# Attention stage of a two-layer hybrid encoder: Q/K and V tiles on semaphores of their own, requested as each buffer frees, and six gate products ahead of the first attention step

## The chip, the cores and the metric

The kernel runs on the 8 cores of one Trainium2 chip. Each core holds one of the 8 batch elements (2048 tokens, 1024 features), works on it alone, and exchanges nothing with the others. The metric is the device time in microseconds of the slowest core.

A core has five instruction streams that run in order, each by itself: TensorE (PE, with its weight loads as PEld), VectorE (DVE), ScalarE (ACT), GpSimd (POOL) and SyncE (SP). They meet only at semaphores. SP does nothing but wait and issue DMAs; POOL issues DMAs too, beside some arithmetic.

## The reference, cut to what matters

Layer 0 is a state-space and Mamba-2 mixer with a SwiGLU FFN and is not touched here. Layer 1 mixes tokens by two head groups, retention (4 heads) and gated linear attention (4 heads), multiplies each with a SiLU gate, projects, and runs a second SwiGLU FFN. The retention part of the reference, of which the other head group is a variant with a data-dependent decay and no mean:

```python
def step(state, inp):
    qc, kc, vc = inp
    inner = jnp.einsum('bhid,bhjd->bhij', qc, kc) * dmat
    out = (jnp.einsum('bhij,bhjv->bhiv', inner, vc)
           + jnp.einsum('bhid,bhdv->bhiv', qc, state) * q_decay)
    state = state * chunk_decay + jnp.einsum('bhjd,hj,bhjv->bhdv', kc, k_decay, vc)
    return state, out
...
o = ((o - mu) * lax.rsqrt(var + NORM_EPS)).reshape(bsz, seqlen, RET_VAL_W) * norm_g.astype(f32)
return (o * jax.nn.silu(g.astype(f32))).astype(q.dtype)
...
mix = jnp.concatenate([y_c, y_d], axis=-1) @ od_out_w[i]
h = h + mix
h = h + swiglu(hn, ffn_gate_w[layer], ffn_up_w[layer], ffn_down_w[layer])
```

## The kernel before, in words

Layer 1 has two stages with a barrier between them. The first (`qk_stream` beside half of `vg_stream`) makes Q, K, a transposed copy of K (`d_Kst`) and V, and stores them in device memory. The second, `mixer1_ffn1`, is the one that changes. Three streams of work are merged in it by an order that is written out ahead of time:

- **attention** (`attention_stream`): 16 chunks of 128 tokens, each once for the retention heads and once for the gated heads, so 32 passes j = 0 to 31. Pass j = 2c and j = 2c+1 belong to chunk c. A loop over i = 0 to 34 with five small steps k = 0 to 4 spreads each pass over three values of i, 175 steps in all. Scores of pass i are at k = 0 (PE, line 2379), their mask at k = 1 (DVE, 2455). The rest of pass j = i-1: output products at k = 1 (PE, 2393 and 2395, event `o_mm`), state products at k = 2 (PE, 2402, event `st_mm`), state update at k = 3 (DVE, 2465). Then for pass j = i-2: normalisation on POOL at k = 0 (2511 to 2525), the product with the gate tile `a_G` at k = 2 (DVE, 2489, written to `a_fin`, event `f_made`), transposes at k = 3 (PE, 2415), and the scaled copy to `a_yc` at k = 4 (DVE, 2496).
- **dense work**: first 64 gate products (`vg`, line 1871: 8 matmuls each into one of three PSUM banks, an activation on ACT at 1882 into one of four staging tiles, a store to `d_G` by SP at 1890), then `f_stream`: for each of four blocks of 512 tokens 16 units of output projection, a gap for the norm, 44 units of gate and up products (PE 1357, DVE 1426, ACT 1400) and 16 units of down projection (1370). Their weights come through POOL's DMA queue (line 1298), at most seven loads of 256 KB ahead of the product that uses them.
- **the final norm**, near the end.

`plan_of` makes the merged order: a list of 0 (one attention step) and 1 (one dense unit). `weave` plays this list once for each engine, so that every engine's instructions stand in it in the same relative order, SP's too. A generator runs its first part only when its first turn comes. For the first block the plan is `evenly(50, 64)`: 50 attention steps and 64 gate products, spread evenly, beginning with one gate product. In the FFN part the attention steps go at about one for two dense units.

SP's part of attention sets when tiles are requested. Q, K, Ks (the copy of K), V have two buffers each, chosen by the chunk's parity; G has four. `qkv(c)` issues the four loads Q, K, Ks, V of chunk c on one semaphore; from chunk 2 on it first waits for `st_mm` of pass 2c-3, the last reader of the buffers. `gates(j)` waits until the staging store of its gate columns has landed and until `f_made` of pass j-4, and loads G of pass j. The order in SP's stream is: `qkv(0)`; then at odd i = 2c-1, k = 0: `qkv(c)`; at every i, k = 4: `gates(i-1)`. So between the loads of chunk c and of chunk c+1 stand `gates(2c-2)` and `gates(2c-1)`. In the FFN part SP has no other work and is held back by its waits alone: the two gate loads are issued right behind the four loads of `qkv(c)`. On PE, the scores of an even pass wait for all four tiles.

Of the kernel before, what the change touches and what calls it, by code (L numbers as in the profile page):

```python
# [15 lines left out]
NT = L // 128  # L16
# [1208 lines left out]
def evenly(n_a, n_b):  # L1225

    return [w for _, w in sorted([((i + 0.5) / n_a, 0) for i in range(n_a)] + [((i + 0.5) / n_b, 1) for i in range(n_b)])]


def plan_of(n_mix, mix_of_block, gap_steps, lead=0):  # L1230

    plan, done = [], 0
    per = UNITS + gap_steps
    for b in range(NB):
        first = mix_of_block[b]
        if b == 0 and lead:
            plan += evenly(first, lead)
            done = first
        plan += [0] * (first - done)
        done = first  # L1240
        last = mix_of_block[b + 1] if b + 1 < NB else n_mix
        span = last - first
        head = min(4, span)
        for s in range(per):
            plan.append(1)
            want = first + (head * s // 20 if s < 20 else head + (s - 19) * (span - head) // (per - 20))
            plan += [0] * (want - done)
            done = want
    plan += [0] * (n_mix - done)
    return plan  # L1250
# [499 lines left out]
def mixer0_ffn0(C):  # L1750
# [19 lines left out]
    def mix_load(b, u):  # L1770
# [5 lines left out]
        if u == 20 and b + 1 < NB:  # L1776
# [4 lines left out]
    ffn_ = f_stream(C, 0, 12, "p_out0", mix_k, mix_ready, mix_load, f_buffers(C), C.psums("f_ps", 3, [128, 512], F32),  # L1781
                    lambda: None, lambda b: nc.vector.wait_ge(*h_in[b].at(0)))
    plan = plan_of((NT + 2) * 10, [(4 * b + 5) * 10 + 5 for b in range(NB)], 4)
    weave(C, [mix, ffn_], plan)
    C.release(m)
# [520 lines left out]
def attention_stream(C, yc):  # L2306

    nc, I, eblast = C.nc, C.I, C.eblast
    v, g, s, t_ = nc.vector, nc.gpsimd, nc.scalar, nc.tensor
    state = C.sbufs("a_st", 2, [128, 4, 256], F32)  # L2310
    state_bf = C.sbufs("a_stb", 2, [128, 4, 256], BF16)
    Qc = C.sbufs("a_Q", 2, [128, 8, 128], BF16)
    Kc = C.sbufs("a_K", 2, [128, 8, 128], BF16)
    Ksc = C.sbufs("a_Ks", 2, [128, 1024], BF16)
    Vc = C.sbufs("a_V", 2, [128, 2048], BF16)
# [9 lines left out]
    pA = C.X0[:].rearrange("p (h t) -> p h t", h=4)  # L2325
    pout, pstt = C.X12, C.X34
    tri_b = C.tri1[:, :].unsqueeze(1).to_broadcast([128, 4, 128])
    qkv_in, g_in = C.slots("a_qkv_in", 2), C.slots("a_g_in", 4)
    begun, at_mm, at_masked, o_mm, st_mm, o_out, st_new, st_cast, sq_done = C.events(
        "a_begun", "a_at_mm", "a_at_masked", "a_o_mm", "a_st_mm", "a_o_out", "a_st_new", "a_st_cast", "a_sq")  # L2330
    st_step, var_made, r_made, on_step, on_made, f_made, f_turned, y_out = C.events(
# [4 lines left out]
    def steps():  # L2336
        for i in range(N + 3):
            for k in range(5):
                yield i, k

    def sp():
        def qkv(c):
            tok = slice(c * 128, (c + 1) * 128)
            e = qkv_in[c % 2]
            if c >= 2:
                nc.sync.wait_ge(*st_mm.at(2 * (c - 2) + 1))
            nc.sync.dma_start(out=Qc[c % 2][:], in_=C.d_QsT[:, tok].rearrange("(k p) t -> p k t", p=128)).then_inc(*e.inc())
            nc.sync.dma_start(out=Kc[c % 2][:], in_=C.d_KsT[:, tok].rearrange("(k p) t -> p k t", p=128)).then_inc(*e.inc())
            nc.sync.dma_start(out=Ksc[c % 2][:], in_=C.d_Kst[tok, :]).then_inc(*e.inc())
            nc.sync.dma_start(out=Vc[c % 2][:], in_=C.d_V[tok, :]).then_inc(*e.inc())  # L2350

        def gates(j):
            c, mx = j // 2, j % 2
            if j >= 4:
                nc.sync.wait_ge(*f_made.at(j - 4))
            nc.sync.wait_ge(*C.vs_stored[c % 4].at(max(C.g_group[c // 4, 2 * mx], C.g_group[c // 4, 2 * mx + 1])))
            nc.sync.dma_start(out=Gc[j % 4][:], in_=C.d_G[c * 128:(c + 1) * 128, mx * 1024:(mx + 1) * 1024]).then_inc(*g_in[j % 4].inc())

        qkv(0)
        for i, k in steps():  # L2360
            c = (i + 1) // 2
            if i % 2 == 1 and k == 0 and c < NT:
                qkv(c)
            if 1 <= i <= N and k == 4:
                gates(i - 1)
            yield

    def pe():
        for i, k in steps():
            if i < N and k == 0:  # L2370
                c, mx = i // 2, i % 2
                if mx == 0:
                    t_.wait_ge(*qkv_in[c % 2].at(4 * (c // 2) + 3))
                if i >= 3:
                    t_.wait_ge(*y_out.at(i - 3))
                elif i > 0:
                    t_.wait_ge(*at_masked.at(i - 1))
                for h in range(4):
                    ins = t_.matmul(pA[:, h, :], Kc[c % 2][:, mx * 4 + h, :], Qc[c % 2][:, mx * 4 + h, :])
                ins.then_inc(*at_mm.inc())  # L2380
            j = i - 1
            if 0 <= j < N and k == 1:
                c, mx = j // 2, j % 2
                t_.wait_ge(*at_masked.at(j))
                if j > 0:
                    t_.wait_ge(*o_out.at(j - 1))
                if j >= 2:
                    t_.wait_ge(*st_cast.at(j - 2))
                else:
                    t_.wait_ge(*begun.at(4))  # L2390
                for h in range(4):
                    ov = pout[:, h // 2, (h % 2) * 256:(h % 2 + 1) * 256]
                    t_.matmul(ov, att[j % 2][:, h, :], Vc[c % 2][:, mx * 1024 + h * 256:mx * 1024 + (h + 1) * 256],
                              start=True, stop=False)
                    ins = t_.matmul(ov, Qc[c % 2][:, mx * 4 + h, :], state_bf[mx][:, h, :], start=False, stop=True)
                ins.then_inc(*o_mm.inc())
            if 0 <= j < N and k == 2:
                c, mx = j // 2, j % 2
                if j > 0:
                    t_.wait_ge(*st_new.at(4 * (j - 1) + 3))  # L2400
                for h in range(4):
                    ins = t_.matmul(pstt[:, h // 2, (h % 2) * 256:(h % 2 + 1) * 256],
                                    Ksc[c % 2][:, mx * 512 + h * 128:mx * 512 + (h + 1) * 128],
                                    Vc[c % 2][:, mx * 1024 + h * 256:mx * 1024 + (h + 1) * 256])
                ins.then_inc(*st_mm.inc())
            j = i - 2
            if 0 <= j < N and k == 3:
                t_.wait_ge(*f_made.at(j))
                if i < N:
                    t_.wait_ge(*at_masked.at(i))  # L2410
                elif j > 0:
                    t_.wait_ge(*y_out.at(j - 1))
                tr = C.X0[:].bitcast(BF16).rearrange("p (a t) -> p a t", a=8)
                for kk in range(8):
                    ins = t_.transpose(tr[:, kk, :], fin[:, kk * 128:(kk + 1) * 128], C.identb[:])
                ins.then_inc(*f_turned.inc())
            yield
# [84 lines left out]
    def pool():  # L2502
        g.wait_ge(*begun.at(4))
        for i, k in steps():
# [21 lines left out]
            yield  # L2526

    return {"pe": pe, "act": act, "dve": dve, "pool": pool, "sp": sp}


# [79 lines left out]
def mixer1_ffn1(C, vg, mem):  # L2610
# [16 lines left out]
    def ring_free():  # L2627
        nc.gpsimd.wait_ge(*C.vg_mm.at(127))

    mix = attention_stream(C, yc)  # L2630
    gates = vg(64, 128)
    ffn_ = f_stream(C, 1, 16, "p_out1", mix_k, mix_ready, mix_load, mem, C.P3, ring_free, lambda b: None)
# [5 lines left out]
    def dense(eng):  # L2638
# [5 lines left out]
        return run  # L2644

    plan = plan_of((2 * NT + 3) * 5, [(8 * b + 10) * 5 for b in range(NB)], 4, 64)
    last = 64 + (NB - 1) * (UNITS + 4)
    after = [last + i * 16 // 24 for i in range(24)] + [last + 18] + [last + 22 + i * 3 // 2 for i in range(24)]
# [71 lines left out]
```

## Time and profile before

| | us |
|---|---|
| median of 3 runs | 2526.56 |
| the 3 runs | 2427.86, 2526.56, 2643.44 |
| the profiled execution | 2439.7 |
| its span (core 1, the slowest) | 2438.3 |
| spans of all cores | 2395.0 to 2438.3 |
| attention stage with FFN, from the barrier to the last product of attention | about 1528 to 2249 |
| granted TensorE clock, mean of core 1 | 0.907 |

The span runs from the first to the last instruction of the slowest core; 1.4 us of the execution lie outside it. TensorE is busy for 2028.9 us of it (83%), VectorE 47%, ScalarE 34%, GpSimd 27%. Times in the rows are microseconds from the start of the span.

### The profile page before, as it was taken

To read this page: it belongs to the slowest core of one execution; us is meant where nothing else is said; L and a number is where in the kernel's file an instruction comes from. 1 tells how busy PE (TensorE), PEld (TensorE's weight loads), DVE (VectorE), ACT (ScalarE), POOL (GpSimd) and SP (SyncE) were. 2 spreads that over 40 slices of the span, in tenths; PEclk is the share of its full clock that TensorE was granted. 3 is DMA by queue.
4 is the path that set the end of the run, shared out by engine and by line. 5 is a ranking of instruction groups with operands and counts; after the bars stand their busy time and mean duration, and the time that the engine had idled before them with its cause. 6 is when DMAs were issued, how large, how long until landed. Compare 5 with 4: busy or idle time off the path is not lost.

```text
span 2438.3 us, 35374 instructions; the slowest of 8 cores (2395.0 to 2438.3 us)
## 1 busy us (share of the span) xinstructions
PE 2028.9 (83%) x11432; PEld 944.0 (39%) x11432; DVE 1155.1 (47%) x1751; ACT 817.5 (34%) x1229; POOL 669.1 (27%) x955
## 2 busy tenths in 40 slices
PE   2638778548998998989959999798889899899897
PEld 0324434213443443434424444344444344344333
DVE  6557787674545536422155333243444354353232
ACT  1216566423514514311041344343321231231411
POOL 0001011253533534422103300123343353353221
PEclk9769899758999999999979999899898899899899
DMA  6311222338898898988862652556799789698697
GB/s 146 70 26 36 49 58 67 100 111 142 146 175 134 154 163 141 138 125 121 130 109 69 139 123 75 131 146 145 132 169 160 127 161 189 122 168 136 106 203 147
DMA packets 239521, 304.11 MB, mean 125 GB/s; under 512 B 79856, under 2 KB 142960, under 8 KB 237680
## 3 DMA queue, kind: packets, MB, share of 16 engines
q0 software_dynamic: 97136, 188.33, 50.5%
q1 hardware_dynamic: 142208, 113.52, 15.7%
q8 instruction: 99, 1.62, 0.3%
q14 instruction: 78, 0.64, 0.1%
HBM read 438.02 MB, written 52.04 MB: 201 GB/s over the span
## 4 chain that ended last, share of the span: by engine, by line
PE 63%; DVE 7%; DMA 4%; ACT 3%; issue 3%; SPq 1%; POOL 1%; DVEq 0%; ACTq 0%; POOLq 0%; PEldq 0%
PE f_ps L1357 12%; PE l_ps L1357 11%; PE l_ps L1871 7%; PE f_ps L1370 6%; PE l_ps L1370 6%; PE l_ps L1344 5%; PE f_ps L1344 4%; PE l_x L2012 2%; DMA a_V<-d_V 1%; PE l_x L2051 1%; DMA l_region<-p_gu 1%; PE l_x L2057 1%; DVE l_region L1442 1%; DVE f_hn L1442 1%; PE l_x L2038 1%
## 5 line engine op out<-in xcount | busy, mean ns | idle before, releaser
L1357 PE MATMUL l_ps<-l_region 128*128 128x512 bf16 x1408 | 341.8, 400 | 38.2 <-DVE l_region L1442 33.7
L1357 PE MATMUL f_ps<-f_hn,f_w 128*128 128x512 bf16 x1408 | 325.0, 388 | 29.9 <-DVE f_hn L1442 29.9
L1871 PE MATMUL l_ps<-l_region 128*128 128x512 bf16 x1024 | 239.2, 386 | 6.7 <-SPq L162 3.1
L1357 PEld LDWEIGHTS l_ps<-l_region 128*128 128x128 bf16 x1408 | 140.5, 102 | 210.5 <-issue 100.6
L1357 PEld LDWEIGHTS f_ps<-f_hn,f_w 128*128 128x128 bf16 x1408 | 137.4, 100 | 201.1 <-issue 53.4
L1298 POOL DMA_DIRECT2D l_region<-p_gu x176 | 94.5, 538 | 266.4 <-PE l_ps L1357 214.2
L1370 PE MATMUL l_ps<-l_region 128*128 128x512 bf16 x704 | 159.9, 384 | 0.2 <-issue 0.2
L1370 PE MATMUL f_ps<-f_aT,f_w 128*128 128x512 bf16 x704 | 157.6, 383 | 0.0
L1298 POOL DMA_DIRECT2D f_w<-p_gu x176 | 94.8, 540 | 222.0 <-PE f_ps L1357 195.3
L1426 DVE TENSOR_TENSOR f_aT<-f_sg,f_ps 128x512 bf16<-128x512 f32 x88 | 60.5, 688 | 196.5 <-PE f_ps L1357 168.6
L1871 PEld LDWEIGHTS l_ps<-l_region 128*128 128x128 bf16 x1024 | 99.5, 99 | 119.9 <-issue 19.2
L1882 ACT ACTIVATE l_region<-l_ps 128x512 bf16<-128x512 f32 x128 | 76.1, 598 | 202.3 <-PE l_ps L1871 189.6
L1344 PE MATMUL l_ps<-a_yc,l_region 128*128 128x512 bf16 x512 | 126.5, 401 | 20.4 <-DVE a_yc L2496 13.2
L1426 DVE TENSOR_TENSOR l_region<-l_region,l_ps 128x512 bf16<-128x512 f32 x88 | 60.4, 687 | 171.3 <-PE l_ps L1357 171.3
L1400 ACT ACTIVATE l_region<-l_ps 128x512 f32<-128x512 f32 x88 | 52.6, 598 | 242.8 <-PE l_ps L1357 242.7
L720 DVE SCALAR_TENSOR_TENSOR acc<-xr,cw,acc 128x512 f32<-128x512 f32 x144 | 107.0, 751 | 45.8 <-POOL xr L735 20.6
L648 PE MATMUL px<-hT 128*128 128x512 bf16 x384 | 96.8, 398 | 27.8 <-POOLq L162 13.9
L1370 PEld LDWEIGHTS f_ps<-f_aT,f_w 128*128 128x128 bf16 x704 | 68.5, 99 | 83.7 <-issue 8.9
L1370 PEld LDWEIGHTS l_ps<-l_region 128*128 128x128 bf16 x704 | 69.0, 99 | 81.2 <-issue 9.4
L1400 ACT ACTIVATE f_sg<-f_ps 128x512 f32<-128x512 f32 x88 | 52.6, 598 | 128.8 <-PE f_ps L1357 128.4
L1344 PEld LDWEIGHTS l_ps<-a_yc,l_region 128*128 128x128 bf16 x512 | 51.9, 102 | 87.9 <-issue 41.4
L1400 ACT ACT_TABLE_LOAD x36 | 46.2, 1283 | 99.9 <-PE f_ps L1357 67.9
(374 smaller groups left out, 3292.5 us busy)
## 6 DMA issues: line engine op xcount, KB each, us to landing
f_w<-p_gu POOLq DMA_DIRECT2D x176, 256.0 KB, 5.7
l_region<-p_gu POOLq DMA_DIRECT2D x176, 256.0 KB, 7.1
f_w<-p_dn POOLq DMA_DIRECT2D x64, 352.0 KB, 8.5
l_region<-p_dn POOLq DMA_DIRECT2D x64, 352.0 KB, 10.7
l_region<-p_out POOLq DMA_DIRECT2D x64, 256.0 KB, 5.5
f_w<-p_out POOLq DMA_DIRECT2D x64, 192.0 KB, 4.9
l_region<-p_vg POOLq DMA_DIRECT2D x9, 1024.0 KB, 11.3
hT<-p_xT SPq DMA_DIRECT2D x4, 2048.0 KB, 17.6
```

The costliest lines, as they stand in the source:

```text
L648: ins = t_.matmul(px_now, ring[slot][:, k, c0:c0 + 128], hnT[:, k, b * 512:(b + 1) * 512], start=(k == 0), stop=(k == KT - 1))
L720: v.scalar_tensor_tensor(acc[it % 3][:], xr[it % 3][:, k:k + 512], cw[:, ft, k:k + 1], acc[it % 3][:], ALU.mult, ALU.add).then_inc(*tapped ...
L1298: g.dma_start(out=ring[n % R][:, 0:k, :].rearrange("p k f -> p (k f)"), in_=src).then_inc(*w_in[n % R].inc())
L1344: ins = t_.matmul(ps[1 + dt_ % 2][:], w[:, k, :], mix_k(b, kk), start=(kk == 0), stop=(kk == nk - 1))
L1357: ins = t_.matmul(ps[m % 3][:], w[:, k, :], hn[:, k, :], start=(k == 0), stop=(k == KT - 1))
L1370: ins = t_.matmul(ps[(dt_ + 2) % 3][:], w[:, k, :], aT[:, f, :], start=(f == 0), stop=(f == FT - 1))
L1400: s.activation(sg[n % 2][:], ps[(m - 1) % 3][:], AF.Silu).then_inc(*silued.inc())
L1426: v.tensor_tensor(aT[:, ft, :], sg[n % 2][:], ps[(2 * ft + 1) % 3][:], ALU.mult).then_inc(*acted.inc())
L1442: v.scalar_tensor_tensor(hn[:, k, :], hT[:, k, tb], C.gcols[:, 2 + layer, k:k + 1], rs[:], ALU.mult, ALU.mult).then_inc(*normed.inc())
L1871: ins = nc.tensor.matmul(C.P3[n % 3][:], hnT[:, k, t * 128:(t + 1) * 128], w_ring[i % 3][:, k, :], start=(k == 0), stop=(k == KT - 1))
L1882: nc.scalar.activation(vst[n % 4], C.P3[n % 3][:], AF.Silu if isg else AF.Copy).then_inc(*made.inc())
L2012: ins = t_.matmul(r_banks(n)[half], wqk[isk][:, k, c0:c0 + 128], hnT[:, k, blk], start=(k == 0), stop=(k == KT - 1))
```

## The change

Four edits, all in layer 1's second stage:

```diff
-            plan += evenly(first, lead)
+            plan += [1] * 6 + evenly(first, lead - 6)
...
-    qkv_in, g_in = C.slots("a_qkv_in", 2), C.slots("a_g_in", 4)
+    qk_in, kv_in, g_in = C.slots("a_qk_in", 2), C.slots("a_kv_in", 2), C.slots("a_g_in", 4)
...
-        def qkv(c):
+        def qk(c):
             tok = slice(c * 128, (c + 1) * 128)
-            e = qkv_in[c % 2]
+            e = qk_in[c % 2]
+            if c >= 2:
+                nc.sync.wait_ge(*o_mm.at(2 * (c - 2) + 1))
+            nc.sync.dma_start(out=Qc[c % 2][:], in_=C.d_QsT[:, tok].rearrange("(k p) t -> p k t", p=128)).then_inc(*e.inc())
+            nc.sync.dma_start(out=Kc[c % 2][:], in_=C.d_KsT[:, tok].rearrange("(k p) t -> p k t", p=128)).then_inc(*e.inc())
+
+        def kv(c):
+            tok = slice(c * 128, (c + 1) * 128)
+            e = kv_in[c % 2]
             if c >= 2:
                 nc.sync.wait_ge(*st_mm.at(2 * (c - 2) + 1))
-            nc.sync.dma_start(out=Qc[c % 2][:], in_=C.d_QsT[:, tok].rearrange("(k p) t -> p k t", p=128)).then_inc(*e.inc())
-            nc.sync.dma_start(out=Kc[c % 2][:], in_=C.d_KsT[:, tok].rearrange("(k p) t -> p k t", p=128)).then_inc(*e.inc())
+            nc.sync.dma_start(out=Vc[c % 2][:], in_=C.d_V[tok, :]).then_inc(*e.inc())
             nc.sync.dma_start(out=Ksc[c % 2][:], in_=C.d_Kst[tok, :]).then_inc(*e.inc())
-            nc.sync.dma_start(out=Vc[c % 2][:], in_=C.d_V[tok, :]).then_inc(*e.inc())
...
-        qkv(0)
+        for c in range(2):
+            qk(c)
+            kv(c)
         for i, k in steps():
-            c = (i + 1) // 2
-            if i % 2 == 1 and k == 0 and c < NT:
-                qkv(c)
+            c = i // 2 + 1
+            if i % 2 == 0 and 2 <= c < NT:
+                if k == 2:
+                    qk(c)
+                if k == 3:
+                    kv(c)
             if 1 <= i <= N and k == 4:
                 gates(i - 1)
             yield
...
-                    t_.wait_ge(*qkv_in[c % 2].at(4 * (c // 2) + 3))
+                    t_.wait_ge(*qk_in[c % 2].at(2 * (c // 2) + 1))
...
                 t_.wait_ge(*at_masked.at(j))
+                if mx == 0:
+                    t_.wait_ge(*kv_in[c % 2].at(2 * (c // 2) + 1))
```

The scores wait for Q and K alone, and the output products of the even pass for V and Ks. On SP, `qk(c)` and `kv(c)` stand at i = 2c-2, k = 2 and k = 3. The order of SP's stream is now, for each chunk: `qk(c)`, `kv(c)`, `gates(2c-3)`, `gates(2c-2)`. The loads of chunk 1 are issued with those of chunk 0, ahead of all gate loads and of the gate stores that follow them in the plan.

## Rows read from the trace of the kernel before

**Rows 1.** The page, its first line: the profiled span.
```profile
span 2438.3 us, 35374 instructions; the slowest of 8 cores (2395.0 to 2438.3 us)
```

**Rows 2.** Waits of PE, 1250 to 2440 us: total, times, longest (us).
```profile
PE l_x L2379 <- DMA a_V<-d_V: 20.5, 2, 12.9
PE l_x L2379 <- DVE a_yc L2496: 6.8, 8, 2.6
```

**Rows 3.** Timeline, 1528 to 1544 us: start, duration, engine, line, operation [idle, releaser].
```profile
1528.36 2.40 PE L1871 MATMUL l_ps<-l_region 128*128 128x512 bf16 x8 [3.07 <-SPq L162]
...
1533.15 0.32 SPq L1890 DMA_DIRECT2D d_G<-l_region  x1
1533.51 0.45 SPq L2347 DMA_DIRECT2D a_Q<-d_QsT  x1
1534.00 1.21 SPq L2348 DMA_DIRECT2D a_K<-d_KsT  x1
1535.55 4.22 SPq L2349 DMA_DIRECT2D a_Ks<-d_Kst  x1
1539.83 0.41 SPq L2350 DMA_DIRECT2D a_V<-d_V  x1
...
1543.70 0.58 PE L2379 MATMUL l_x<-a_Q,a_K 128*128 128x128 bf16 x4 [12.95 <-DMA a_V<-d_V]
```

**Rows 4.** Timeline: three gate products in a row.
```profile
1564.38 5.34 PE L1871 MATMUL l_ps<-l_region 128*128 128x512 bf16 x24 [0.96 <-ACT l_region L1882]
```

**Rows 5.** Loads of a_K issued 1585 to 1590 us, from issue to landing.
```profile
DMA to landing us min/median/max: 5.8/5.8/5.8
```

**Rows 6.** Windows 1560 to 1680 us: length, then each engine's busy time.
```profile
sum 120.00, PE 112.47 PEld 57.55 DVE 54.29 ACT 58.51 POOL 33.39; mean PE 37.49 PEld 19.18 DVE 18.10 ACT 19.50 POOL 11.13
```

**Rows 7.** Waits of all engines, 1528 to 1760 us: the gate tile.
```profile
DVE a_fin L2489 <- DMA a_G<-d_G: 8.2, 4, 2.8
```

**Rows 8.** Timeline, 1764 to 1803 us, around the loads of chunk 7.
```profile
1764.89 0.27 PE L2395 MATMUL l_x<-a_stb,a_Q 128*128 128x256 bf16 x1
...
1767.41 0.37 SPq L2347 DMA_DIRECT2D a_Q<-d_QsT  x1
...
1773.20 11.82 SPq L2350 DMA_DIRECT2D a_V<-d_V  x1
...
1781.02 1.22 DVE L2489 TENSOR_TENSOR a_fin<-a_on,a_G 128x1024 bf16<-128x1024 f32 x1
...
1785.17 2.61 SPq L2357 DMA_DIRECT2D a_G<-d_G  x2
...
1786.72 0.70 PE L2415 MATMUL l_x<-identb,a_fin 128*128 128x128 bf16 x8
...
1802.37 0.59 PE L2379 MATMUL l_x<-a_Q,a_K 128*128 128x128 bf16 x4 [7.51 <-DMA a_V<-d_V]
```

**Rows 9.** Loads of a_G issued 1785 to 1795 us, from issue to landing.
```profile
DMA to landing us min/median/max: 18.9/19.0/19.0
```

**Rows 10.** Window: start:end, length, busy (count) by engine, clock, DMA share, GB/s.
```profile
1780.00:1795.00 15.00, 14.86 (x78) 7.24 (x76) 8.80 (x15) 4.69 (x6) 4.81 (x10) 0.95 1.08 195
```

**Rows 11.** Weight loads that POOL issued 1786 to 1802 us.
```profile
L1298 POOL DMA_DIRECT2D l_region<-p_gu x5: 527/528/635, 1787.4 to 1799.7; - x5
```

**Rows 12.** The page, DMA issues: count, KB of each, median us to landing.
```profile
l_region<-p_gu POOLq DMA_DIRECT2D x176, 256.0 KB, 7.1
```

**Rows 13.** Timeline around the loads of chunk 12.
```profile
2007.53 1.65 SPq L2357 DMA_DIRECT2D a_G<-d_G  x2
2012.51 1.22 DVE L2489 TENSOR_TENSOR a_fin<-a_on,a_G 128x1024 bf16<-128x1024 f32 x1
```

**Rows 14.** Loads of a_G issued 2007 to 2020 us, from issue to landing.
```profile
DMA to landing us min/median/max: 15.6/16.9/18.2
```

**Rows 15.** Timeline around the loads of chunk 15.
```profile
2160.47 4.06 SPq L2357 DMA_DIRECT2D a_G<-d_G  x4
2162.87 1.22 DVE L2489 TENSOR_TENSOR a_fin<-a_on,a_G 128x1024 bf16<-128x1024 f32 x1
```

**Rows 16.** Loads of a_G issued 2160 to 2170 us, from issue to landing.
```profile
DMA to landing us min/median/max: 12.6/14.7/15.6
```

## The prediction

> **What bounds the kernel now.** The page's first line gives the span that I reckon against, 2438.3 us on core 1 [rows 1]; with 1.4 us outside it the profiled execution took 2439.7. I then read the waits of PE, because PE is the busiest engine and the change touches only what PE waits for. Two of them are the loads of Q, K, Ks and V: 20.5 us in two waits [rows 2]. The timeline shows where. The first is at the head of the stage: one gate product, then 12.95 us of nothing until V lands [rows 3]. The second, 7.51 us, comes at 1794.9 to 1802.4, when SP needed 11.82 us to get the V load issued and it landed late [rows 8]. So 20.5 us is the whole prize of the loads, 0.8% of the span.
>
> Next I looked at what rides on the same SP stream behind these loads, since SP works in order. In the FFN part SP has nothing but waits and loads: the G tiles follow V at once, two loads at 1785.17 [rows 8]. How close G runs to its use is the second thing to see: the product with G on DVE already waited for G four times in the lead, 8.2 us in all [rows 7], and landings of G in the FFN part take 13 to 19 us [rows 9, 14, 16], because the window there moves 195 GB/s with its DMA engines at a share of 1.08, that is full [rows 10].
>
> **The change part by part.**
>
> *Six gate products first.* In SP's stream they stand ahead of attention's first turn too, with their six stores, and `evenly(50, 58)` begins with a seventh. So Q(0) is still requested behind the store of the last product ahead of the scores, as before, and what the six products add is not cover for the load but work that is done in front of it. Seven products end at 1528.36 + 2.40 + 6 x 1.78 = 1541.4 (24 matmuls in 5.34 us, so 1.78 a product [rows 3, 4]). The last store follows 1.1 us later (before it was 2.4 us, with a table load in it), Q right behind, and K is issued at 1543.4. With a landing of 5.8 [rows 5] the scores start at 1549.2: a wait of 7.8 us where 12.95 stood. The gain is then 5.2, and it comes from the scores no longer waiting for Ks and V, which SP issued 1.55 and 5.83 us after K [rows 3]. Bounds: 1 if K takes as long as all four tiles did, 9.7 us from K's issue to the scores [rows 3]; 12.95 if the wait were gone. I take 5, the nearer row.
>
> The load of chunk 1 is now issued with it. Two sets of Q, K, Ks, V cost SP 2 x 6.7 = 13.4 us from 1542.5 (1533.51 to 1540.24 for one [rows 3]), and the gate stores stand behind them until 1555.9. ACT has four staging tiles and PE three banks, seven products or 12.5 us of work after 1549.2, so this costs nothing; with the cover gone it would be some us once.
>
> The lead keeps 58 products for the same 50 steps. PE is busy there for 112.47 of 120 us [rows 6], and its short waits are on `a_yc` right ahead of the scores, eight of them [rows 2]. Between the transposes and the scores lie two steps, 2.56 products before and 2.32 after: 0.24 x 1.78 = 0.43 us less cover, eight times, 3.4 us. The bounds are 0 and the lead's whole idle time again, 7.5. I take 3.
>
> *Earlier requests.* In the lead the buffers were requested early enough that no wait on them shows after the first. In the FFN part only one request in ten was late, chunk 7. Q and K now leave at `o_mm`, whose last product ended at 1765.16, against 1767.41 for the request: 2.2 us earlier [rows 8]; and V is not needed until the output products of the next i. The 7.5 us go. Bounds 0 and 7.5; I take all.
>
> *What is moved: the G loads of odd passes.* This is the step that the change does not name. Before, `gates(2c-1)` stood behind `qkv(c)`; it was issued a whole chunk ahead of use. Now SP meets `qk(c)`, `kv(c)`, `gates(2c-3)` in this order. `kv(c)` holds SP until `st_mm` of pass 2c-3, and only then come V, Ks and G of that same pass 2c-3, whose product on DVE stands five steps later. The trace has both ends of this race. G behind the loads of chunk 7 was issued at 1785.17 and landed 18.9 us later, 1804.1; the DVE product of pass 11, which would need that place in the queue, ran at 1781.02 [rows 8, 9]. It would be 23.1 us late. Behind this DVE product stand the mask, the state update and the FFN's own multiply at 1426, and PE's transposes wait for it directly: in the trace they start 4.5 us after it ends (1786.72 against 1782.24 [rows 8]), which is PE's slack. Less the 2.2 us head start and the 4.5, PE would stand for 16.4.
>
> PE standing still relieves the queue. POOL issued five weight loads of 256 KB between 1787 and 1800 [rows 11, 12], 1.31 MB, which a halted PE would not free slots for; at 195 GB/s [rows 10] that is 6.7 us. So 9.7 us remain for chunk 7. Chunk 12: G issued at 2007.53 and landed 15.6 to 18.2 later, pass 21 ran at 2012.51 [rows 13, 14], late by 10.6 to 13.2, in the middle 11.9; less 2.2 and 4.5, and less 2 for one or two loads not issued, 3.2. Chunk 15: 2160.47 and 12.6 to 15.6 against 2162.87 [rows 15, 16], late by 11.7, and 3.0 stay. Of the seven other chunks of the FFN part I take nothing: at a block's start the steps are long and G lands in time, and in the remaining four the lateness read in the same way is about that of head start and slack. In the lead G has a gate store or two between it and `kv`, so V and Ks are issued while SP would wait anyhow; 0, with the 8.2 of [rows 7] as the most it could double. Sum for G: 15.9 us, between 0 (all in time) and the uncut lateness of the rival below.
>
> A rule speaks for the change here. What the rows show is that a request made 2.2 us earlier takes the place of another made a chunk earlier [rows 8]. The Trainium skill, DMA: Bandwidth & Descriptors, section Rules for kernel authors, says to issue a DMA early, compute, and wait on its semaphore late. By it alone both V waits go and nothing comes; that is the first rival.
>
> **Sum.** -5 (first wait) + 3 (thinner lead) - 7.5 (chunk 7's V) + 15.9 (late G) = +6.4 us on 2439.7: **2446**. The median of the runs shown, 2526.56, is 87 us above the profiled execution and the fastest, 2427.86, 12 below. Nothing in the trace explains that spread; I stand on the profiled time, and the range reaches upward for it.
>
> **Rivals.**
>
> *G in time.* For it: the quiet landing of 5.8 us [rows 5] would fit well in the 13.6 us between the request of chunk 7 and pass 11's product [rows 8]; Q and K ahead of V spread the burst, and the V load is moved in front of Ks. Against it: DMA engines at 1.08 in just these windows. It gives -20.5 + 3 at best, -12.5 + 3 with the first wait only cut: 2422 to 2430. By the rule of the Trainium skill's page named above, the time would be 2439.7 - 20.5 = 2419. Chance 0.25.
>
> *G late without relief, slower.* PE's slack may be used up already by the block that the DVE queue makes, and weights already issued keep the queue full. Then the lateness counts uncut: 23.1 + 11.9 + 11.7 = 46.7, and the four middle chunks add some 6 each as an estimate (half of the smaller ones), 24; less the 12.5 gained and 2.2 seven times, +46, and the clock's fall after each stall on top: 2486 to 2500. It passes 2% (49 us) when nearly all of seven odd passes stall PE by 8 us net. Chance 0.14.
>
> *The loads are hidden anyway.* Cores without the second V wait gain only at the start; the slowest core is then another one and the time does not move, 2435 to 2441. I count it in the forecast, whose chance is 0.57.
>
> *Faster by over 2%.* No row holds 49 us on these loads; 0.04 for what I overlook and for the spread of the runs. A measurement of this kernel tells about 2% from no change.
>
> Range: G in time from a fast execution, 2427.9 - 12.5 = 2415, up to 2560: the rival's 2490 and most of the spread to the median and beyond. Faster 0.04, same 0.82, slower 0.14.
>
> **What would show it.** In the changed profile: PE's wait at 2379 names Q or K and its first is about 8 us near 1541; no wait of 7.5 near 1795. SP's own waits divide between `o_mm` and `st_mm`. The DVE wait of 2489 on a_G is the test: in the FFN part, at odd passes, with PE waiting at 2415 or 1357 behind it; above 30 us in all for the forecast, and near 8 for the first rival. The transposes at 2415 should show waits on `a_fin` of over 10 us in all. The prediction is wrong if G at odd passes lands within 13 us of `st_mm`, or if PE's FFN products do not follow DVE's stall.

## The result, and the profile after

The changed kernel is slower by 1.0%: the ratio of its executions to those of the kernel before is 1.0100, with a 95% interval of 1.0076 to 1.0125. The profiled execution took 2444.97 us, span 2443.6 on core 6. The medians of seven runs each, 2546.43 after and 2427.86 before, can't be set against each other, since the ratio leaves out four runs after and three before in which cores of one die ran at a lower clock; the runs that it uses took 2420 to 2428 us before and 2445 to 2448 after, some 24 us more.

The page's first line, then the waits of PE in the second half of the execution (total, times, longest, in us), and the wait of VectorE on the gate tile. Lines of the code have moved: 2379 is now 2390 (scores), 2489 is 2502 (the product with the gate tile), 2415 is 2428 (transposes), 2402 is 2415 (state products), 2393 and 2395 are 2406 and 2408 (output products).

```profile
span 2443.6 us, 35208 instructions; the slowest of 8 cores (2420.5 to 2443.6 us)
```

```profile
PE l_x L2428 <- DVE a_fin L2502: 24.8, 4, 11.7
...
PE l_x L2390 <- DMA a_K<-d_KsT: 8.6, 1, 8.6
PE l_x L2390 <- DVE a_yc L2509: 7.8, 7, 2.6
```

```profile
DVE a_fin L2502 <- DMA a_G<-d_G: 53.8, 10, 17.0
```

Set beside the rows before: the waits of 20.5 us on V [rows 2] are gone, and 8.6 us on K stand at the head in place of 12.95 [rows 3]. VectorE's waits for the gate tile went from 8.2 us to 53.8 [rows 7], and TensorE's transposes now wait 24.8 us for what VectorE makes of it, where it was 0.6 at most on any core. Of the 53.8 us, 43.8 are at odd passes of the FFN part. All eight cores show it: 46.5 to 54.6 us on VectorE, 19.8 to 25.5 on TensorE.

The timeline of core 6 shows one of the two large events (start, duration, engine, line, operation, and in brackets the idle time before it and what ended it):

```profile
1830.12 0.37 SPq L2347 DMA_DIRECT2D a_Q<-d_QsT  x1
1830.54 1.00 SPq L2348 DMA_DIRECT2D a_K<-d_KsT  x1
...
1835.30 13.53 SPq L2355 DMA_DIRECT2D a_V<-d_V  x1
...
1848.88 1.63 SPq L2356 DMA_DIRECT2D a_Ks<-d_Kst  x1
...
1850.66 3.05 SPq L2363 DMA_DIRECT2D a_G<-d_G  x2
...
1871.14 1.23 DVE L2502 TENSOR_TENSOR a_fin<-a_on,a_G 128x1024 bf16<-128x1024 f32 x1 [16.96 <-DMA a_G<-d_G]
...
1872.63 1.01 PE L2428 MATMUL l_x<-identb,a_fin 128*128 128x128 bf16 x8 [11.69 <-DVE a_fin L2502]
```

And the landing of the two gate loads issued there, and the window in which TensorE stood (length, then busy time of PE, PEld, DVE, ACT, POOL, granted clock, DMA share, GB/s):

```profile
DMA to landing us min/median/max: 19.2/19.7/20.3
```

```profile
1858.00:1873.00 15.00, 3.26 (x17) 1.55 (x17) 1.85 (x3) 0.00 (x0) 1.08 (x2) 0.68 0.76 176
```

To be read in order: Q and K of chunk 9 leave at `o_mm`. SP then waits for `st_mm` and takes 13.53 us to get the V load issued. Only behind it and Ks comes G, two loads, of passes 15 and 16, at 1850.66. They land 19.2 to 20.3 us after their issue. The product of pass 15 on VectorE waited 16.96 us for the first of them; TensorE ran on until 1860.9 and then stood for 11.69 us. The granted clock of that window is 0.68, and behind it, from 1873 to 1880 and from 1880 to 1890 us, 0.72 and 0.66: the clock was at half its full speed for part of each. The second such event is at chunk 13, pass 23, with 15.94 and 10.66 us.

Where the time went can be measured on the scores, which mark the passes. From VectorE's first instruction of the stage to the scores of pass 10 (the lead) it took 170.1 to 173.8 us over the eight cores before; after, on cores 0, 1, 4 and 6, 170.1 to 176.7. From pass 10 to pass 31 (the FFN part) it took 464.4 to 465.8 us on cores 5, 6 and 7 before, whose granted clock was among the highest, and 480.8 to 490.8 on the five others; after, on the same four cores, 488.9 to 497.4. So the lead gave nothing back, and the loss lies in the FFN part, 23 to 33 us against cores 5 to 7 of before. Against core 4 of before (487.4 us at a clock of 0.918, with two further waits on V of 7.3 and 10.5 us) it is less, 2 to 10 us: the kernel before had a loss of its own in this part, on some cores.

### The profile page after: what moved, and what is told of

The parts are those of the page before. It is cut to its first block, busy times and chain, and to the rows that moved or that the text cites. A ratio compares the mean times of both kernels' runs of the same rounds, so it can differ in the third digit from the quotient of the medians.

```text
span 2443.6 us, 35208 instructions; the slowest of 8 cores (2420.5 to 2443.6 us)
## 1 busy us (share of the span) xinstructions
PE 1996.2 (82%) x11236; PEld 939.5 (38%) x11432; DVE 1155.7 (47%) x1751; ACT 816.9 (33%) x1229; POOL 671.8 (27%) x955
## 3 DMA queue, kind: packets, MB, share of 16 engines
q1 hardware_dynamic: 142208, 113.52, 15.9%
## 4 chain that ended last, share of the span: by engine, by line
PE 58%; DMA 8%; DVE 7%; issue 4%; ACT 3%; SPq 2%; POOL 1%; DVEq 0%; ACTq 0%; POOLq 0%; PEldq 0%
PE f_ps L1357 12%; PE l_ps L1357 9%; PE l_ps L1871 7%; PE f_ps L1370 6%; PE l_ps L1344 5%; PE l_ps L1370 4%; PE f_ps L1344 3%; DMA l_region<-p_gu 3%; PE l_x L2012 2%; DMA a_G<-d_G 2%; PE l_x L2051 1%; PE l_x L2057 1%; SPq L2355 1%; DMA l_region<-p_dn 1%; DVE l_region L1442 1%
## 5 line engine op out<-in xcount | busy, mean ns | idle before, releaser
L1357 PE MATMUL l_ps<-l_region 128*128 128x512 bf16 x1373 | 324.2, 386 | 46.9 <-DVE l_region L1442 33.7
L1357 PE MATMUL f_ps<-f_hn,f_w 128*128 128x512 bf16 x1374 | 317.1, 384 | 32.2 <-DVE f_hn L1442 29.9
L1871 PE MATMUL l_ps<-l_region 128*128 128x512 bf16 x997 | 237.9, 388 | 7.6 <-SPq L162 3.4
L1370 PE MATMUL l_ps<-l_region 128*128 128x512 bf16 x687 | 158.4, 384 | 1.9 <-DMA l_region<-p_dn 0.9
L1344 PE MATMUL l_ps<-a_yc,l_region 128*128 128x512 bf16 x501 | 123.9, 397 | 19.8 <-DVE a_yc L2509 13.2
L648 PE MATMUL px<-hT 128*128 128x512 bf16 x376 | 95.4, 398 | 29.7 <-POOLq L162 14.2
```

The lines of the kernel that those rows point to most:

```text
L648: ins = t_.matmul(px_now, ring[slot][:, k, c0:c0 + 128], hnT[:, k, b * 512:(b + 1) * 512], start=(k == 0), stop=(k == KT - 1))
L1344: ins = t_.matmul(ps[1 + dt_ % 2][:], w[:, k, :], mix_k(b, kk), start=(kk == 0), stop=(kk == nk - 1))
L1357: ins = t_.matmul(ps[m % 3][:], w[:, k, :], hn[:, k, :], start=(k == 0), stop=(k == KT - 1))
L1370: ins = t_.matmul(ps[(dt_ + 2) % 3][:], w[:, k, :], aT[:, f, :], start=(f == 0), stop=(f == FT - 1))
L1871: ins = nc.tensor.matmul(C.P3[n % 3][:], hnT[:, k, t * 128:(t + 1) * 128], w_ring[i % 3][:, k, :], start=(k == 0), stop=(k == KT - 1))
```

## The experiments

The theory after the result, **G**: the odd gate loads, issued a chunk later and behind the four chunk loads, are the loss. The rivals: **B**, that the earlier requests of Q, K and V collide with the weight loads wherever G stands; **L**, that the six products taken out of the lead make the loss. All ratios are to the kernel before, with their 95% intervals. "Scores of pass 10" are counted from VectorE's first instruction of the stage, on cores 0, 1, 4 and 6 where nothing else is said.

**The gate load put back ahead (g_first).** The changed kernel, with this loop on SP:

```diff
+            if i % 2 == 0 and 2 <= i <= N and k == 1:
+                gates(i - 1)
             if i % 2 == 0 and 2 <= c < NT:
                 if k == 2:
                     qk(c)
                 if k == 3:
                     kv(c)
-            if 1 <= i <= N and k == 4:
+            if i % 2 == 1 and 1 <= i <= N and k == 4:
                 gates(i - 1)
```

> The changed kernel with one thing put back: on SP the gate load of each odd pass stands ahead of the loads of the next chunk again (i even, k = 1) instead of behind them. Theory G (the odd gate loads come late because they wait behind st_mm and the four loads): the two DVE waits of 14 to 17 us on a_G at passes 15 and 23 and the PE waits on a_fin behind them (20 to 25 us) go, and the ratio to the kernel before is 0.994 to 1.000. Rival B (the earlier Q/K and V requests collide with the weight loads, wherever G stands): ratio stays near 1.010. Rival L (the six products ahead thin out the lead): ratio also stays above 1.005.

Measured: 0.9965 (0.9926 to 1.0005). Waits on the slowest core, as above:

```profile
PE l_x L2392 <- DMA a_K<-d_KsT: 8.9, 1, 8.9
...
DVE a_fin L2504 <- DMA a_G<-d_G: 6.3, 1, 6.3
PE l_x L2430 <- DVE a_fin L2504: 2.7, 2, 2.2
```

The two large waits are gone and with them the whole loss. What is left, 6.3 us, is one wait at pass 2 in the lead. From pass 10 to 31 it takes 463.6 to 470.3 us on the eight cores, some 28 us less than the changed kernel at the median (464.6 against 492.2). The V loads of chunks 9 and 13 still take 12.2 to 13.6 us to be issued; with G ahead of them nobody waits. B and L fall: every early request and the six products are still in this kernel. (In the FFN part Q and K leave 0.1 us behind the end of the output products here, as in the changed kernel.)

**The gate load moved back alone (g_late_only).** The kernel before, one semaphore, same wait, same four loads, no products ahead:

```diff
         qkv(0)
+        qkv(1)
         for i, k in steps():
-            c = (i + 1) // 2
-            if i % 2 == 1 and k == 0 and c < NT:
+            c = i // 2 + 1
+            if i % 2 == 0 and k == 3 and 2 <= c < NT:
                 qkv(c)
```

> The kernel before with only the place of its four chunk loads changed: chunks 0 and 1 at the start, later ones at i = 2c-2, k = 3, ahead of the odd gate load; one semaphore, the wait on st_mm and the order of the four loads as before, no products ahead. In the FFN part the four loads leave at the same event as before, and only the odd gate load moves. Theory G: ratio 1.005 to 1.012, with DVE waits on a_G of 14 to 17 us at passes 15 and 23 and 15 to 25 us of PE waits on a_fin. Rival B: nothing is requested earlier in the FFN part, ratio 0.998 to 1.002. Rival L: 0.998 to 1.002.

Measured: 1.0135 (1.0067 to 1.0203), on the slowest core:

```profile
DVE a_fin L2490 <- DMA a_G<-d_G: 73.4, 9, 15.6
PE l_x L2416 <- DVE a_fin L2490: 36.4, 7, 11.4
PE l_x L2380 <- DMA a_V<-d_V: 11.3, 1, 11.3
```

The move alone, without one request in the FFN part being made earlier, is a loss clear of noise, and at least near that of the whole change, whose 1.0100 lies in this interval. This is theory G shown from the other side. The expectation missed the size, 1.0135 where it had at most 1.012 and 36.4 us of PE waits on this core where it had at most 25, and which passes wait. On core 1 they are 11 and 13 (15.6 and 14.9 us), 19, 21 and 27 (8 to 11), and none at 15 and 23; cores 0 and 6 spread 3.5 to 11.4 us over 11, 13, 15, 19, 21, 23 and 27. The timeline of pass 11 on core 1:

```profile
1763.06 0.37 SPq L2347 DMA_DIRECT2D a_Q<-d_QsT  x1
1763.48 0.99 SPq L2348 DMA_DIRECT2D a_K<-d_KsT  x1
1764.51 11.38 SPq L2349 DMA_DIRECT2D a_Ks<-d_Kst  x1
...
1775.93 0.43 SPq L2350 DMA_DIRECT2D a_V<-d_V  x1
1776.51 0.86 SPq L2357 DMA_DIRECT2D a_G<-d_G  x2
1792.33 1.23 DVE L2490 TENSOR_TENSOR a_fin<-a_on,a_G 128x1024 bf16<-128x1024 f32 x1 [15.57 <-DMA a_G<-d_G]
```

With all four loads in one burst the third is held for 11.38 us here; with Q and K sent off at `o_mm`, in the changed kernel, the V load of this chunk took 0.3 to 0.9 us to be issued, and the gate load behind it made VectorE wait 1.9 us at most. So the gate loads of chunks 7 and 8 are late with the whole burst and hardly with the split one, and those of chunks 9 and 13 are late with the split one. The two kernels differ in the order of V and Ks and in the six products too; that it is the split is an inference.

**The semaphores alone (sems_only).** The changed semaphores and waits at SP's places of before, no products ahead:

```diff
-            if i % 2 == 1 and k == 0 and c < NT:
-                qkv(c)
+            if i % 2 == 1 and k == 0 and c < NT:
+                qk(c)
+                kv(c)
```

> Separate semaphores and the two waits of the changed kernel, V ahead of Ks, but SP's places as before (both at i = 2c-1, k = 0) and no products ahead. All theories: no late gate loads. The first wait of the scores names K and is 7 to 9 us where 12 stood, a second wait on V is absent, and the time falls by 3 to 6 us: ratio 0.997 to 0.999. If the semaphores gain nothing the ratio is 1.000.

Measured: 0.9977 (0.9932 to 1.0022); 11 runs, the lower ones 2411 to 2420 us. The interval includes no change, so the gain of 3 to 6 us is not shown by the ratio. The trace has less waiting: on the slowest core

```profile
PE l_x L2387 <- DMA a_K<-d_KsT: 8.6, 1, 8.6
...
DVE a_fin L2499 <- DMA a_G<-d_G: 4.2, 2, 3.0
```

and no second wait on V on any of the eight cores. Scores of pass 10 come after 169.4 to 172.0 us, the FFN part takes 464.5 to 465.6 us on all four and 463.4 to 468.6 on all eight. The later V waits of cores 1, 3 and 4 before don't occur. This kernel too sends Q and K off 0.1 us behind the output products, where the kernel before sent them 2.2 to 10.7 us behind them, so it holds the earlier requests of the FFN part without the late gate loads, and rival B falls a second time.

**The six products alone (six_only).** The kernel before with

```diff
-            plan += evenly(first, lead)
+            plan += [1] * 6 + evenly(first, lead - 6)
```

> The kernel before with only the six gate products ahead. The loads of chunk 0 still stand behind the stores of all products ahead of them, so the first wait keeps 11 to 13 us, and the six products are taken out of the lead, where they covered short waits: ratio 1.000 to 1.002 by theory G and by the prediction's +3. Rival L (the thin lead is what cost 24 us): 1.005 to 1.010.

Measured: 1.0029 (0.9978 to 1.0080), which tells neither the forecast nor 1.005 apart. The trace tells more. On the slowest core, PE waits for V three times, 36.2 us in all with 14.3 the longest; on five of the eight cores it is one wait of 10.2 to 12.8 at the head, about as long as without the six. The three others, with a second or third wait on V, are the three slowest: 2434.3, 2427.1 and 2418.1 us with 36.2, 24.3 and 15.3 us of waits on V. Scores of pass 10: 173.4 to 179.2 us, against 170.1 to 173.8 before. The six products cover nothing, since the loads are requested behind their stores, and the lead pays about 5 us for them.

**The gate load between (g_between).** The changed kernel, `gates(i - 1)` right behind `qk(c)` at k = 2 for even i, ahead of the wait on `st_mm` and of V and Ks.

> The changed kernel with the odd gate load between qk and kv: behind o_mm and the Q and K loads, but ahead of the wait on st_mm and of V and Ks. It tells how much of the lateness comes from V, Ks and their wait. Theory G: the DVE waits at passes 15 and 23 shrink from 14 to 17 us to 3 to 10, PE waits on a_fin to under 12 in all, ratio 1.000 to 1.005. If Q and K alone hold G back, the waits stay at 12 us or more and the ratio at 1.008 or more.

Measured: 1.0071 (1.0044 to 1.0098).

```profile
DVE a_fin L2503 <- DMA a_G<-d_G: 26.6, 3, 9.4
PE l_x L2429 <- DVE a_fin L2503: 12.5, 4, 4.2
```

The waits at passes 15 and 23 are 9.3 to 13.8 us over the eight cores, less than the 13.2 to 17.3 of the changed kernel, but mostly above the 3 to 10 that were expected. The ratio lies between the two ranges that had been named, nearer to that of "Q and K alone hold G back". It is G that is held now (SP on core 7, chunk 9):

```profile
1821.77 0.37 SPq L2347 DMA_DIRECT2D a_Q<-d_QsT  x1
1822.19 1.24 SPq L2348 DMA_DIRECT2D a_K<-d_KsT  x1
1823.59 17.00 SPq L2363 DMA_DIRECT2D a_G<-d_G  x1
```

Its issue takes 16.6 to 18.1 us at chunks 9 and 13. The load that SP issues third, behind Q and K, is the one that gets held there, whichever it is (V, Ks and G in three kernels). With only Q and K ahead of it in SP's queue, G is late there.

**The gate load on another queue (g_on_act).** The changed kernel; for even i from 12 on, `gates(i - 1)` is waited for and issued by ACT at the same step, k = 4, and left out of SP's stream:

```diff
+            if 12 <= i <= N and i % 2 == 0 and k == 4:
+                s.wait_ge(*f_made.at(j - 4))
...
+                s.dma_start(out=Gc[j % 4][:], in_=C.d_G[c * 128:(c + 1) * 128, 1024:2048]).then_inc(*g_in[j % 4].inc())
```

> The changed kernel with the odd gate loads of passes 11 to 31 issued by ACT at the same step (i even, k = 4) instead of by SP: the same bytes at about the same time, but not behind SP's waits nor behind a V load whose issue takes 13 us. If SP's held issue makes G late, the DVE waits at passes 15 and 23 fall under 6 us and the ratio is 0.996 to 1.002. If the bytes in flight make it late (the DMA engines are full, whoever issues), the waits stay above 10 us and the ratio near 1.010.

Measured: 1.0007 (0.9990 to 1.0024). The timeline around chunk 9 on core 7, and the landings of the eleven loads:

```profile
1835.49 0.33 ACTq L2439 DMA_DIRECT2D a_G<-d_G  x1
...
1839.32 14.66 SPq L2355 DMA_DIRECT2D a_V<-d_V  x1
...
1858.12 1.22 DVE L2507 TENSOR_TENSOR a_fin<-a_on,a_G 128x1024 bf16<-128x1024 f32 x1
```

```profile
DMA to landing us min/median/max: 2.9/8.6/10.3
```

SP's V load is held as long as ever, 14.66 us, while G lands at most 10.3 us after its issue through ACT and VectorE waits for nothing at pass 15. Set beside g_between this is a test of the queue alone: at chunks 9 and 13 G is issued 1.4 to 1.6 us behind Q here and 1.3 to 2.1 there, with Q and K just issued by SP in both. Through SP its issue took 16.6 to 18.1 us and it landed 31 to 36 us after the start of the issue; through ACT 0.33 and 8.2 to 9.9. The DMA engines were as busy as there (1.04 on core 1 from 1822 to 1840). Core 7 here, with length, busy time of PE, PEld, DVE, ACT, POOL, granted clock, DMA share and GB/s:

```profile
1835.50:1844.00 8.50, 8.50 (x49) 4.24 (x48) 5.65 (x10) 2.62 (x5) 1.58 (x3) 1.00 1.06 188
```

So a share of 1.06 did not keep a gate tile from landing in time: what was late was its turn in SP's queue. The wait that is left, 13.6 us in six pieces, is in the lead but for 0.2, where this kernel leaves G behind the chunk loads.

**Chunk 0 requested first (early_g_first, early_no_six, early_sems).** `qk(0)` and `kv(0)` are issued when the stage is set up, before any turn of the plan, so ahead of the first gate store. The first keeps g_first's order and the six products, the second has one product ahead, the third has SP's places of before and the six products.

> g_first (odd gate loads back ahead of the chunk loads) and the loads of chunk 0 issued ahead of the first gate product's store, so that the six products ahead of attention really run beside them. Theory G with the account of the start (six products are work in front of the load, not cover): the first wait of the scores, 8 to 10 us on a_K in the changed kernel, goes to under 1 us, and the time falls by 6 to 9 us against g_first: ratio to the kernel before 0.991 to 0.995. If the start is bound by something else (the clock after the barrier, the stores) the ratio stays at that of g_first, 0.9965.

> As early_g_first, but with the plan of the kernel before: one gate product ahead of the scores. Chunk 0's loads leave 4 to 5 us earlier than in the kernel before, so the first wait is 4 to 7 us on a_K. Against early_g_first it trades about 5 us of wait at the head for six more products as cover in the lead (3 us by the prediction): ratio 0.993 to 0.997. If the six products are worth nothing even when they do cover the load, it equals early_g_first.

> sems_only with the loads of chunk 0 issued ahead of the first store and the six products running beside them: what helped in each run put together, with SP's order of the kernel before. The scores of pass 10 come 166 to 169 us after the barrier, no wait on a_K at the head, no DVE wait on a_G over 3 us but the one at pass 2: ratio 0.994 to 0.997. If the earlier requests of the changed order were worth anything in the FFN part, it is slower than early_g_first (0.9967) by 2 us or more; by theory G it equals it.

| | ratio | interval | scores of pass 10, us | first scores, us |
|---|---|---|---|---|
| early_g_first | 0.9967 | 0.9944 to 0.9989 | 166.1 to 169.8 | 13.6 to 13.9 |
| early_no_six | 0.9972 | 0.9935 to 1.0009 | 170.7 to 174.4 | 10.4 to 12.1 |
| early_sems | 0.9961 | 0.9946 to 0.9976 | 162.8 to 170.1 | 13.7 to 13.9 |

The head wait on K is gone where the six products run beside the load, and over all eight cores the scores of pass 10 come some 3 us sooner than in sems_only at the median. The ratio of early_g_first moves less than the 6 to 9 us expected: it is that of g_first, though its scores of pass 10 come at 166.1 to 169.8 us against 170.4 to 178.4 there, a gain for which both intervals leave room. The timeline of core 3 of early_g_first shows where a part went:

```profile
1536.97 7.34 SPq L2355 DMA_DIRECT2D a_Ks<-d_Kst  x1
...
1544.72 13.30 SPq L1890 DMA_DIRECT2D d_G<-l_region  x7
...
1556.80 3.38 PE L1871 MATMUL l_ps<-l_region 128*128 128x512 bf16 x8 [7.02 <-ACT l_region L1882]
```

The Ks load is held 7.34 us and the first gate store goes out at 1544.72 behind it; ACT runs out of staging tiles, and PE waits 7.02 us for ACT. A wait of the same kind took the place of the one removed. early_sems and early_g_first are equal within their intervals. This doesn't tell what earlier requests are worth, though the expectation took it to: in the FFN part both send off Q and K 0.1 us behind the output products and V 0.1 us behind the state products, and in both the odd gate load stands ahead of them. What they are worth could be told by sems_only alone, and its interval includes no gain. In early_no_six the head wait stayed 7.9 to 8.9 us where 4 to 7 were expected; the first scores come only some 1.5 us sooner than in sems_only (12.0 to 13.6 us), though the loads leave ahead of the first store. early_sems and early_g_first are the two kernels here whose intervals lie below 1, by 0.4% and 0.3% in the middle.

**The changed kernel without the six products (no_six).**

> The changed kernel without the six products ahead; semaphores, waits and SP's order as changed, so the odd gate loads are late as before. Theory: the late gate loads cost 20 to 25 us and stay, while the six products cost 2 to 5 us (scores of pass 10 come 173 to 179 us after the barrier in six_only, 171 to 174 in the kernel before): ratio 1.005 to 1.009, a little below the changed kernel's 1.010. If the products ahead were the cost, the ratio falls to 1.000.

Measured: 1.0088 (1.0072 to 1.0105). VectorE waits 52.1 us for G in 11 pieces, the longest 15.8, on the slowest core; scores of pass 10 after 169.4 to 172.2 us, FFN part 489.3 to 497.3. The late gate loads keep their price. The six products would account for some 3 us of the 24 by the middles (1.0100 against 1.0088), but the intervals overlap.

## Why the prediction was right or wrong

**The size was wrong.** The forecast was +6.4 us, no change that can be told; measured is +24, 1.0% with an interval of 0.76% to 1.25%. That the number 2446 stands next to the 2445 of the profiled execution is luck: two errors cancel. The base, 2439.7, was 12 to 20 us above the runs that the ratio uses (cores 0 to 3 of that execution show a clock of 0.904 to 0.907, the others 0.915 to 0.921), and the sum was as much too low. The mechanism it named, late gate loads, is the one that made the loss. The term that failed is its size: 15.9 us where g_first against the changed kernel gives some 33 by the ratios (0.9965 and 1.0100) and some 28 by the FFN part of the traces. The other terms, -9.5 in all, agree with the -8.4 (0.9965, from -18 to +1) of g_first against the kernel before, within a wide interval.

*First wait, -5.* Right in kind and near in size. PE's wait names K, 8.6 us in the trace (7.7 to 10.0 on the eight cores), where the text gave 7.8. Against 11.0 to 12.95 on V before, some 3 us are gained at the median.

*Thinner lead, +3.* The sign was right. The six products cost 3 to 5 us by the scores of pass 10 (six_only against before, the changed kernel against no_six), and with them the lead as a whole gains nothing: 170.1 to 176.7 us against 170.1 to 173.8. The reason that the text gave, less cover for the waits on `a_yc`, is hardly to be seen: they went from 6.8 to 7.8 us. New is a wait of 1.9 us on `a_fin` at pass 2, behind a gate load. The rest of the 3 to 5 us is not taken apart.

*Chunk 7's V, -7.5.* The wait went, as foretold. Whether it belonged to the time that the change is measured against can't be read from the profiled execution alone. Cores 1, 3 and 4 had a later V wait there and the five others none. Core 4, whose clock was not lowered (0.918), had two:

```profile
PE l_x L2379 <- DMA a_V<-d_V: 28.7, 3, 11.0
```

It was the slowest of cores 4 to 7, 2423.5 us against 2395.0 to 2410.5, and that is where the runs that the ratio uses end, at 2420 to 2428. In six_only the slowest cores are those with later V waits as well, and in sems_only, without them, the FFN part takes 463.4 to 468.6 us on every core. So a term of this kind may well belong in the sum; no trace here shows the kernel before in one of those runs. From a base of 2424 the same sum gives 2430.

*Late gate loads, +15.9.* The step that failed is the sentence "Of the seven other chunks of the FFN part I take nothing". The text priced chunks 7, 12 and 15 with 9.7, 3.2 and 3.0 us of PE wait; measured on core 6, none of the three makes PE wait more than 1 us, and chunks 9 and 13, taken at nothing, cost 11.69 and 10.66. So 15.9 stood for 22.3 us of standing and some 28 of time, and all of it at the wrong chunks. The rest of the 28 is not taken apart; the lower clock behind the stops may be in it. Below it lies the assumption that a landing read behind the old order holds for the new one, and it was made from one core. On core 6 before, the place of chunk 9 reads:

```profile
1834.85 0.37 SPq L2347 DMA_DIRECT2D a_Q<-d_QsT  x1
1835.26 0.82 SPq L2348 DMA_DIRECT2D a_K<-d_KsT  x1
1836.13 16.61 SPq L2349 DMA_DIRECT2D a_Ks<-d_Kst  x1
...
1852.78 1.19 SPq L2350 DMA_DIRECT2D a_V<-d_V  x1
1853.65 1.22 DVE L2489 TENSOR_TENSOR a_fin<-a_on,a_G 128x1024 bf16<-128x1024 f32 x1
1854.12 3.18 SPq L2357 DMA_DIRECT2D a_G<-d_G  x2
```

```profile
DMA to landing us min/median/max: 15.6/16.3/17.0
```

The first of the two lands at 1871.2, 17.5 us behind the start of the product of pass 15; the changed kernel waits 16.96. Pass 23 reads 16.9 and waits 15.94. But the same reading on the same core gives 14.8, 15.4 and 12.7 us for passes 11, 13 and 21, which wait 1.9, 3.6 and 3.3. And over the eight cores of before it gives 0.3 to 18.2 us for pass 15 and -0.4 to 18.9 for pass 23, where every core of the changed kernel waits 14.2 to 17.3 and 13.2 to 16.8; on core 1, which the text read, it gives 4.2 and 9.5 against 16.3 and 14.4. So eight cores would have shown that chunks 9 and 13 can be late by 17 us, and not which chunks would be. The held load moves: g_late_only, with the burst whole, waits most on core 1 at 11 and 13 and none at 15 and 23, the changed kernel at 15 and 23 on all. That Q and K two microseconds ahead would free chunk 7 was within the first rival's reasons, "Q and K ahead of V spread the burst", and was weighed as a whole, not chunk by chunk.

*Slack and relief.* The slack of 4.5 us held: 16.96 less 11.69 is 5.3. The relief of 6.7 us for weight loads not issued was not seen. G's landing, 19.2 to 20.3 us with PE standing, is no shorter than the 15.6 to 17.0 on core 6 before. POOL issued three weight loads between 1856 and 1862 and the next at 1878, and still G took its time; the window moves 176 GB/s at a DMA share of 0.76. No run shows the discount, and it should not have been taken. Nor did DMA engines at a share near 1 make the landings late by themselves, as the text reasoned: in g_on_act a gate tile landed within 8.4 us at a share of 1.06.

*The rivals.* "G in time" fell, and so did the time that follows from the Trainium skill's rule (DMA: Bandwidth & Descriptors, section Rules for kernel authors: issue early, wait late). The runs agree with the rule where nothing is overtaken: in early_g_first and early_sems, with chunk 0 requested ahead of seven products, no wait on K is left at the head. But g_first against the changed kernel shows that what is issued early on an in-order stream has to be weighed against what it is issued ahead of: 1.3% for one gate load's place. The same page, section Anatomy of one DMA — SWDGE (gpsimd) path, says that a semaphore wait is held by the issuing sequencer, before dispatch; the 40.2 us that SP's own line 2354 waited for `st_mm` in the trace, with G behind it, agree. "G late without relief" had the mechanism but +46 us (its own terms, 46.7 + 24 - 12.5 - 15.4, add to +43) where +24 came: most passes that it counted were in time, or nearly, in the changed kernel. "The loads are hidden anyway" is not settled: the ratios of g_first and sems_only include no gain in the FFN part, but the later V waits of cores 1, 3 and 4 speak against it.

**The signs to look for.** The test that the text named, VectorE's wait on the gate tile at odd passes, above 30 us in all with PE waiting at the transposes behind it, came out at 43.8 in the FFN part, with 22.3 of PE at the transposes. The first wait named K, and no wait near 1795 was left. The line between in time and late was set well: counted from the end of the state products, G of the odd pass landed after 8 to 13 us at chunks 6, 10 and 14, after 12 to 19 at 7, 8, 11, 12 and 15, and after 32 to 36 at 9 and 13.

**What stays open.** Why the third load behind Q and K is held for 12 to 18 us at chunks 9 and 13, and at others only when the burst is whole. On core 6 chunk 9 is requested while POOL issues the 352 KB loads of the down projection, and chunk 13 falls at the same place of the next block; that the two are connected was not tried. Q and K themselves land late there, 22 to 24 and 31 to 36 us after their issue on the eight cores of the changed kernel, against 3 to 18 and 4 to 19 at the other chunks of the FFN part.

## What to carry to other kernels

Where one engine issues loads for several users in order, read for each load the distance between its issue and its use, and after a move also for the ones it has overtaken: here one gate load of 256 KB per chunk, set behind the next chunk's four loads, cost some 28 to 33 us, more than the 20.5 us of waits on the moved tiles. Read such a lateness on all cores of the trace, and take the worst of it as possible at any chunk: a load that is held at one chunk can be held at another once the order changes. Work put ahead of a wait covers a load only if the load's request stands ahead of that work in its own queue too.

## What the runs showed of the hardware

A load of 256 or 512 KB can hold SP at its issue for 12 to 18 us when two loads of 1024 rows of 256 bytes (Q and K) stand just ahead of it: 13.53 us for V in the changed kernel, 18.07 for G in g_between (core 1). They are not enough for it: at chunks 7, 8, 11, 12 and 15 of the changed kernel the V load takes 0.3 to 0.9 us behind them, and at 6, 10 and 14 up to 5.4. In the same place a load issued by ACT was through its issue in 0.33 us and landed within 9.9, with the DMA engines at a share of 1.06. The hold was that of SP's queue, and not of the DMA engines being busy.
